# Last two items of a routed mixture kept on chip: one-hot sums into PSUM in place of the scatter through DRAM

## The chip, the cores and the metric

One core of one Trainium2 chip runs the kernel; there is no communication. The metric is the device time of one execution in microseconds (us). Engines are named as in the profile: PE (TensorE matmul) and PEld (its weight loads), DVE (VectorE), ACT (ScalarE), POOL (GpSimd) and SP (SyncE, which only issues transfers here). A line number as L946 is that of the kernel before.

## The reference

One layer of a decoder trunk for 256 prompt tokens and 8 sample tokens (264 rows of 1024 numbers, f32). A token mixer comes first; it gives the residual stream `x`. What matters here is the channel mixer and the end:

```python
h = rmsnorm(x, norm2_g) * (1.0 + sc2) + sh2
x = x + gt2 * moe(h, ...)        # gt2: one row for the prompt, one row per sample token
y = rmsnorm(x, final_norm_g)
```

`moe` routes each token to 4 of 32 experts. For an expert `e` it computes `hh = h @ w_in[e] + b_in[e]`, a clamped gated activation `act` of it, and adds `comb[:, e] * (act @ w_out[e] + b_out[e])` to the token's sum. Each expert has 12 MB of f32 weights, 403 MB in all.

## The kernel before

The token mixer runs first and leaves the residual stream turned round in SBUF, as `xT`: 128 channels by 8 blocks by 264 tokens. The router's results give a list of *items*: an item is up to 32 routed rows (`SLOTS`) of one expert. The number of items depends on the data; with these inputs there are 49 for 32 experts, 0 to 48. The last item is the only one of expert 31, the last but one belongs to expert 30.

**The weights.** SP streams each expert's weights in six chunks of 2 MB, j = 0 to 3 of `w_expert_in` and 4, 5 of `w_expert_out`, into six buffers (`moe_ring`, whose first three are called `ring`). The loop at L484 to L488 waits until the expert before has used chunk j for the last time (`chunk_used[j]`) and issues the next expert's chunk j.

**One item on PE** (the loop at L968 to L983): `biases`, `hidden(0)`, `turn_hidden` of the item before, `hidden(1)`, `outward` of the item before, `gather` of the item after, `hidden(2)`, `hidden(3)`, `turn_gathered` and `pick` for the item after. So an item's second half runs inside the next item's first half, and the last item's second half behind the loop (L984 to L987). `gather` (L891) takes the 32 rows from `rows` by one-hot matmuls, `hidden` (L922) multiplies by a chunk of `w_expert_in`, `turn_hidden` transposes the activation, `outward` (L946) multiplies by chunks 4 and 5. `hidden`, `gather` and `outward` have weights of 32 columns and write four column groups side by side, 32 partitions each. A matmul of f32 shows as two pieces in the trace. Instructions of one engine run strictly in the order written.

**The other engines per item.** DVE makes the one-hot matrices (`choose`, L1517), adds the shift to the gathered rows (L1526), and makes the activation (L1536 to L1545). ACT copies PSUM to SBUF, and `take_outward` (L1158) writes the expert's result, scaled by the router's weight, into `ostage`, 32 rows, in four pieces. POOL (`scatter`, L1680) copies the rows' token numbers, sets the next item's bias column, and adds `ostage` to the rows of `moe_rows` in DRAM by an indirect accumulating DMA; it waits until that has landed before the next.

**The end.** SP waits until the last scatter has landed (L493) and reloads all of `moe_rows` as `y_in`, three row tiles of 128, 128 and 8 tokens (L496). Meanwhile `rows_turned_back` (L873) transposes `xT` to rows and ACT copies them to `x1_rows`, and PE spreads the gates `gt2` over the partitions (L991, L993). DVE then makes `y = y_in * gates + x1_rows` in two passes per tile (L1557, L1558), ACT squares and sums it (L1192), and a root, a reciprocal and a product with `final_norm_g` (L1568) give the rows that SP stores (L500):

```python
            sp.wait_ge(rows_free, items + 1)
            for t, (t0, n) in enumerate(TILES):
                sp.dma_start(y_in[t][0:n], moe_rows[t0:t0 + n]).then_inc(rows_in[t], 16)
```

## Time and profile before

| | |
|---|---|
| time, median of 3 runs | 1532.75 us (1530.69 to 1534.96) |
| the profiled execution's own time | 1529.73 us |
| its span, first to last instruction | 1528.0 us |
| PE busy, share of the span | 82% |
| DVE, ACT, POOL | 23%, 20%, 12% |
| moved by DMA | 534.38 MB, mean 350 GB/s |

The profile shows one execution. Busy shares are averages over stages with different limits, so the stages have to be read one by one. The token mixer takes about the first 520 us; the experts' loop runs from there to the last chunk's use; what follows is the end described above.

### The profile page before, as it was taken

To read this page: it belongs to the slowest core of one execution; us is meant where nothing else is said; L and a number is where in the kernel's file an instruction comes from. 1 tells how busy PE (TensorE), PEld (TensorE's weight loads), DVE (VectorE), ACT (ScalarE), POOL (GpSimd) and SP (SyncE) were. 2 spreads that over 40 slices of the span, in tenths; PEclk is the share of its full clock that TensorE was granted. 3 is DMA by queue.
4 is the path that set the end of the run, shared out by engine and by line. 5 is a ranking of instruction groups with operands and counts; after the bars stand their busy time and mean duration, and the time that the engine had idled before them with its cause. 6 is when DMAs were issued, how large, how long until landed. Compare 5 with 4: busy or idle time off the path is not lost.

```text
span 1528.0 us, 27699 instructions
## 1 busy us (share of the span) xinstructions
PE 1259.7 (82%) x10935; PEld 692.7 (45%) x10936; DVE 356.3 (23%) x756; ACT 307.9 (20%) x638; POOL 183.5 (12%) x300
## 2 busy tenths in 40 slices
PE   6999999999999789999954698496969666954694
PEld 3777887767887434444421243132423222421241
DVE  1023113333631322222211122121222112211123
ACT  3100122442100222222211122121212111211123
POOL 0240100100180001111000011000100000100010
PEclk9999999999999899999987699797989888987697
DMA  9876734999555388799999999999999999999994
GB/s 367 303 286 227 267 111 149 386 371 402 184 179 226 139 342 338 285 419 421 415 427 427 425 412 423 425 419 426 415 418 411 429 423 416 417 429 426 422 411 170
DMA packets 76681, 534.38 MB, mean 350 GB/s; under 512 B 6428, under 2 KB 7540, under 8 KB 49793
## 3 DMA queue, kind: packets, MB, share of 16 engines
q1 hardware_dynamic: 67330, 503.47, 80.5%
q0 software_dynamic: 8928, 29.54, 6.0%
q10 hardware_dynamic: 391, 0.93, 0.2%
q8 instruction: 22, 0.36, 0.1%
q14 instruction: 10, 0.08, 0.0%
HBM read 508.38 MB, written 28.09 MB: 351 GB/s over the span
## 4 chain that ended last, share of the span: by engine, by line
PE 56%; DMA 40%; DVE 2%; SPq 1%; issue 1%; ACT 0%; DVEq 0%; ACTq 0%; POOL 0%; POOLq 0%
DMA ring<-in_w_expert_in_dram 21%; PE ps L754 16%; PE ps L922 12%; DMA moe_ring<-in_w_expert_out_dram 11%; PE ps L946 9%; DMA moe_ring<-in_w_expert_in_dram 5%; PE ps L511 2%; PE ps L891 2%; PE ps L796 2%; PE ps L837 2%; PE ps L803 2%; PE ps L783 2%; DMA ring<-in_w_in_dram 1%; DMA ring<-in_w_ada_dram 1%; PE ps L558 1%; PE ps L637 1%
## 5 line engine op out<-in xcount | busy, mean ns | idle before, releaser
L922 PE MATMUL ps<-ring,xgT 128*32 128x512 f32 x2352 | 318.7, 664 | 179.0 <-DMA ring<-in_w_expert_in_dram 178.5
L754 PE MATMUL ps<-hT,ring 128*128 128x264 f32 x1152 | 268.8, 391 | 6.1 <-DMA ring<-in_w_in_dram 4.7
L754 PEld LDWEIGHTS ps<-hT,ring 128*128 128x128 f32 x1152 | 218.5, 192 | 59.4 <-issue 14.6
L922 PEld LDWEIGHTS ps<-ring,xgT 128*32 128x32 f32 x2352 | 66.2, 116 | 318.3 <-DMA ring<-in_w_expert_in_dram 185.5
L946 PE MATMUL ps<-moe_ring,actT 128*32 128x256 f32 x3136 | 181.7, 380 | 4.7 <-DMA moe_ring<-in_w_expert_out_dram 4.2
L1526 DVE TENSOR_TENSOR xg<-ps,sh_q 128x256 f32<-128x256 f32 x49 | 20.8, 425 | 554.9 <-PE ps L891 554.9
L1164 ACT ACTIVATE ostage<-ps,slots_w 32x256 f32<-32x256 f32 x196 | 91.6, 467 | 285.9 <-PE ps L946 284.1
L946 PEld LDWEIGHTS ps<-moe_ring,actT 128*32 128x32 f32 x3136 | 99.3, 110 | 86.1 <-issue 18.0
L922 PE MATMUL ps<-moe_ring,xgT 128*32 128x512 f32 x784 | 93.7, 595 | 21.3 <-DMA moe_ring<-in_w_expert_in_dram 21.3
L891 PE MATMUL ps<-rows,picked 128*32 128x256 f32 (+1 forms) x1200 | 81.8, 386 | 1.3 <-DVE picked L1481 1.3
L1156 ACT COPY actT<-ps 128x256 f32<-128x256 f32 x49 | 18.3, 373 | 306.7 <-PE ps L511 306.7
L1678 POOL CAST bias_sel<-ct 96x32 bf16 x49 | 10.2, 208 | 545.9 <-PE ps L922 290.5
L1536 DVE TENSOR_SCALAR glu_g<-ps 64x512 f32<-64x512 f32 x49 | 33.5, 683 | 178.8 <-PE ps L922 178.8
L1688 POOL DMA_INDIRECT moe_rows<-ostage,slot_u x49 | 65.7, 1342 | 35.4 <-issue 34.5
L1147 ACT COPY lin<-ps 64x512 f32<-64x512 f32 x49 | 28.5, 582 | 179.2 <-PE ps L922 179.2
L922 PEld LDWEIGHTS ps<-moe_ring,xgT 128*32 128x32 f32 x784 | 22.9, 109 | 87.2 <-DMA moe_ring<-in_w_expert_in_dram 45.0
L891 PEld LDWEIGHTS ps<-rows,picked 128*32 128x32 f32 (+1 forms) x1200 | 33.4, 108 | 39.6 <-issue 20.6
L511 PEld LDWEIGHTS ps<-ct,act 64*128 64x128 f32 x196 | 27.2, 211 | 52.9 <-issue 52.9
L1517 DVE TENSOR_SCALAR picked<-ct,item_base,rankm 128x128 f32<-128x128 f32 x147 | 42.2, 343 | 25.4 <-issue 25.4
L1683 POOL COPY slot_u<-slots_u 128x1 uint32 x49 | 9.1, 185 | 299.0 <-ACT ostage L1164 299.0
L1267 DVE COPY projT<-ps 128x264 f32<-128x264 f32 x20 | 8.7, 433 | 129.6 <-PE ps L754 129.5
L899 PEld LDWEIGHTS ps<-slot_v,picked 128*128 128x128 f32 x300 | 37.9, 193 | 2.0 <-issue 1.2
(285 smaller groups left out, 1135.3 us busy)
## 6 DMA issues: line engine op xcount, KB each, us to landing
ring<-in_w_expert_in_dram SPq DMA_DIRECT2D x96, 2048.0 KB, 12.3
moe_ring<-in_w_expert_out_dram SPq DMA_DIRECT2D x64, 2048.0 KB, 12.0
moe_ring<-in_w_expert_in_dram SPq DMA_DIRECT2D x32, 2048.0 KB
ring<-in_w_in_dram SPq DMA_DIRECT2D x18, 2048.0 KB, 12.1
ring<-in_w_ada_dram SPq DMA_DIRECT2D x12, 2048.0 KB, 8.7
ring<-in_state_ret_dram SPq DMA_DIRECT2D x8, 1024.0 KB, 10.8
vslot<-in_state_ret_dram SPq DMA_DIRECT2D x8, 1024.0 KB, 10.8
out_dram<-ring POOLq DMA_DIRECT2D x8, 1024.0 KB, 9.1
```

Of the source, the lines that this page charges most:

```text
L511: return nc.tensor.transpose(out, in_, ident[0:in_.shape[0], 0:in_.shape[0]])
L754: mm = nc.tensor.matmul(ps[:, j, 0:T], ring[s][:, k, j * P:(j + 1) * P], hT[:, k, :], start=(k == 0), stop=(k == KC - 1))
L783: mm = nc.tensor.matmul(ps[:, bank, 0:T], a[:, k, m * P:(m + 1) * P], projT[:, Q0 + k, :], start=(k == 0), stop=(k == KC - 1))
L796: mm = nc.tensor.matmul(ps[:, bank, 0:T], b0[:, k, m * P:(m + 1) * P], projT[:, V0 + k, :], start=(k == 0), stop=False)
L891: mm = nc.tensor.matmul(side(6, g)[:, 0:QUARTER], picked[0:n, t, 0:SLOTS], rows[0:n, t, g * QUARTER:(g + 1) * QUARTER], start=(t == 0), st ...
L899: mm = nc.tensor.matmul(ps[:, 5, 0:2], picked[:, t, :], values, start=(t == 0), stop=(t == 2))
L922: mm = nc.tensor.matmul(side(0, g), xgT[:, a, j * SLOTS:(j + 1) * SLOTS], w[:, a, g * COL:(g + 1) * COL], start=False, stop=(j == 3 and a ...
L946: mm = nc.tensor.matmul(side(2, g)[:, 0:QUARTER], actT[:, a, h * SLOTS:(h + 1) * SLOTS], w[:, a, g * QUARTER:(g + 1) * QUARTER], start=Fal ...
L1164: mv = nc.scalar.activation(ostage[:, g * QUARTER:(g + 1) * QUARTER], ps[side, 2, 0:QUARTER], ACT.Copy, scale=slots_w[side, bass.ds(q, 1)])
L1517: ts(picked[:, t, :], const("slot"), item_base[:, bass.ds(q, 1)], rankm[:, t, bass.ds(e, 1)], ALU.add, ALU.is_equal).then_inc(picked_ready, 1)
L1536: ts(glu_g[:], ps[0:2 * SLOTS, 0, :], LIMIT, None, ALU.min).then_inc(glu_ready, 1)
L1688: pool.indirect_dma_start(out=moe_rows, out_offset=bass.IndirectOffsetOnAxis(ap=slot_u[0:SLOTS, 0:1], axis=0), in_=ostage[:], in_offset=No ...
```

## The change

The sum over experts, times the gate, plus the residual stream is now built in PSUM, in banks 4 to 7 for the prompt's 256 rows (`ACC`; bank 4 + g holds the columns 256 g to 256 g + 255 of both row tiles) and in banks 0 and 1 for the 8 sample rows.

- **Begun in the loop.** PE's loop is cut in two at item 24 (`BEGIN_AT`). Between the halves `sums_begun` writes zeros to the four banks and adds `xT`, turned to rows by matmuls with the identity.
- **Items up to the third-last** are scattered to DRAM as before. When the scatter of the third-last has landed and the last `gather` has run (its rows' buffer is `y_in`'s now), POOL, no longer SP, reloads `moe_rows`: two prompt tiles and the sample rows in four column pieces. DVE multiplies the two tiles by the gates and PE adds them to the banks (`rows_added`).
- **The last two items** (`final - 1` and `final`) are not scattered. ACT scales all 128 partitions of `outward`'s result in one operation (`take_scaled`), DVE multiplies by the gates (`gate_outward`), and `combine` adds it: eight matmuls of 32 weight rows each, with a one-hot matrix `slot_rows` from slot to token, row group g into bank 4 + g. A ninth does the sample rows, into bank 2, which DVE adds to `sample_sum`.
- **The last item** is written out behind the loop, with its own order on PE, DVE and ACT.
- **The gates** are loaded in the layouts needed, by nine DMAs on POOL behind `g_final`.
- To free banks 4 to 7, `gather` and `pick` write bank 1 and `turn_hidden` bank 3; the counts of the router go to bank 6. `last_i` holds the last item's number.
- **The end.** Squares and the last product read the sums from PSUM. `x1_rows`, `rows_turned_back`, the spreading of the gates, the last two scatters and DVE's passes L1557 and L1558 are gone. The order of the finish on DVE is a little changed.

```diff
@@ SP, behind the loop over experts
-            items = sp.value_load(cum_i[0:1, E - 1:E], min_val=E, max_val=ITEMS)
-            for j in range(2):
-                sp.wait_ge(chunk_used[j], items)
-                sp.sem_inc(paced, 1)
-            sp.wait_ge(rows_free, items + 1)
-            sp.sem_inc(paced, 1)
-            for t, (t0, n) in enumerate(TILES):
-                sp.dma_start(y_in[t][0:n], moe_rows[t0:t0 + n]).then_inc(rows_in[t], 16)
@@ PE, new functions
+            def sums_begun():
+                for g in range(SIDES):
+                    nc.tensor.matmul(ps[:, ACC + g, :], zero_h[:, 0:P], zero_h[:], start=True, stop=False)
+                    for t in range(2):
+                        for k in range(2):
+                            nc.tensor.matmul(ps[:, ACC + g, t * QUARTER + k * P:t * QUARTER + (k + 1) * P], xT[:, 2 * g + k, t * P:(t + 1) * P], ident, start=False, stop=False)
+
+            def rows_added():
+                pe.wait_ge(sum_fed, FED_ROWS)
+                for t in range(2):
+                    for g in range(SIDES):
+                        nc.tensor.matmul(ps[:, ACC + g, t * QUARTER:(t + 1) * QUARTER], ident, y_in[t][:, g * QUARTER:(g + 1) * QUARTER], start=False, stop=False)
+
+            def combine(last):
+                pe.wait_ge(sum_fed, FED_LAST if last else FED_OUT)
+                for t in range(2):
+                    for g in range(SIDES):
+                        slots = slice(SLOTS * g, SLOTS * (g + 1))
+                        mm = nc.tensor.matmul(ps[:, ACC + g, t * QUARTER:(t + 1) * QUARTER], slot_rows[slots, t * P:(t + 1) * P], gated[slots], start=False, stop=last and t == 1)
+                mm.then_inc(combined, 1)
+                nc.tensor.matmul(ps[0:SIDES * TS, 2, QUARTER:2 * QUARTER], slot_samples[:], out_rows[:], start=True, stop=True).then_inc(combined, 1)
@@ PE, behind the loop
-            rows_turned_back(0, 3)
-            turn_hidden(items - 1)
-            outward(items - 1, last, True)
...
+            with pe.Fori(1, BEGIN_AT) as q:
+                item(q)
+            sums_begun()
+            with pe.Fori(BEGIN_AT, final) as q:
+                item(q)
...
+            biases(final)
+            pe.wait_ge(xgT_ready, final + 1)
+            hidden(0, last)
+            turn_hidden(final - 1)
+            hidden(1, last)
+            outward(final - 1, before)
+            hidden(2, last)
+            hidden(3, last)
+            rows_added()
+            combine(False)
+            turn_hidden(final)
+            pe.wait_ge(sum_fed, FED_SAMPLES)
+            outward(final, last)
+            pe.wait_ge(hidden_taken, 2 * final + 4)
+            pe.sem_inc(paced, 1)
             for h in range(2):
+                nc.tensor.matmul(ps[0:TS, h, :], zero_h[:, 0:TS], zero_h[:], start=True, stop=False)
+            for k in range(KC):
+                nc.tensor.matmul(ps[0:TS, k // 4, (k % 4) * P:(k % 4 + 1) * P], xT[:, k, TP:T], ident, start=False, stop=False)
+            combine(True)
+            pe.wait_ge(sum_fed, FED_ALL)
+            for g in range(SIDES):
+                mm = nc.tensor.matmul(ps[0:TS, g // 2, (g % 2) * QUARTER:(g % 2 + 1) * QUARTER], ident[0:SIDES * TS, TS * g:TS * (g + 1)], sample_sum[:], start=False, stop=(g % 2 == 1))
+            mm.then_inc(combined, 1)
@@ ACT
+            def take_scaled(q):
+                act_e.wait_ge(chunk_used[5], q + 1)
+                act_e.wait_ge(slots_taken, SLOT_STEPS * q + SLOT_STEPS)
+                nc.scalar.activation(out_rows[:], ps[:, 2, 0:QUARTER], ACT.Copy, scale=slots_w[:, bass.ds(q, 1)]).then_inc(eo_taken, 1)
...
+            take_hidden(final - 1)
+            take_scaled(final - 1)
+            squash(final, True)
+            take_hidden(final)
+            take_scaled(final)
@@ DVE, ahead of dues_ready
+            dve.wait_ge(moe_cleared, 32)
+            step(nc.vector.memset(zero_h[:], 0.0))
+            step(ts(last_i[:], ps[:, 6, E:1 + E], -1.0, None, ALU.add))
             dve.sem_inc(dues_ready, 1)
@@ DVE, behind the loop
+            spread_slots(final - 1)
+            dve.wait_ge(gates_in, 16 * 2 * SIDES)
+            dve.wait_ge(late_in, 32)
+            dve.wait_ge(rows_in, 16 * (2 + SIDES))
+            for t in range(2):
+                tt(y_in[t][:], y_in[t][:], gate_all[:], ALU.mult).then_inc(sum_fed, 1)
+            gate_outward(final - 1)
+            make_act(final)
+            dve.wait_ge(combined, SUM_NEXT)
+            step(tt(sample_sum[:], sample_sum[:], ps[0:SIDES * TS, 2, QUARTER:2 * QUARTER], ALU.add))
+            dve.sem_inc(sum_fed, 1)
+            spread_slots(final)
+            gate_outward(final)
...
+            dve.wait_ge(combined, SUM_SAMPLES)
+            step(tt(sample_sum[:], sample_sum[:], ps[0:SIDES * TS, 2, QUARTER:2 * QUARTER], ALU.add))
+            tt(sample_sum[:], sample_sum[:], gate_sample[:], ALU.mult).then_inc(sum_fed, 1)
             variance(0)
-            add_rows(2)
             variance(1)
             finish_rows(0)
+            finish_rows(1)
             variance(2)
-            finish_rows(1)
             finish_rows(2)
@@ POOL, behind the load of g_final, and behind its loop
+            pool.dma_start(gate_all[:], kept_rows[1, 0:1].broadcast_to([P, D])).then_inc(late_in, 16)
+            for g in range(SIDES):
+                cols = slice(g * QUARTER, (g + 1) * QUARTER)
+                pool.dma_start(gate_side[SLOTS * g:SLOTS * (g + 1)], kept_rows[1, 0:1, cols].broadcast_to([SLOTS, QUARTER])).then_inc(gates_in, 16)
+                pool.dma_start(gate_sample[TS * g:TS * (g + 1)], kept_rows[1, 1:NB, cols]).then_inc(gates_in, 16)
...
-            with pool.Fori(1, items) as q:
+            with pool.Fori(1, final) as q:
...
-            scatter(items - 1, None)
+            last = pool.value_load(item_i[0:1, bass.ds(final, 1)], min_val=0, max_val=E - 1)
+            pool.wait_ge(xg_ready, final + 1)
+            pool.sem_inc(paced, 1)
+            for t in range(2):
+                pool.dma_start(y_in[t][:], moe_rows[t * P:(t + 1) * P]).then_inc(rows_in, 16)
+            for g in range(SIDES):
+                pool.dma_start(sample_sum[TS * g:TS * (g + 1)], moe_rows[TP:T, g * QUARTER:(g + 1) * QUARTER]).then_inc(rows_in, 16)
+            pool.wait_ge(eo_taken, final + 1)
+            pool.sem_inc(paced, 1)
+            bias_column(bias_out, last, out_bias_ready)
```

## Rows read from the trace of the kernel before

**Rows 1.** Windows: us, busy (x) of PE, PEld, DVE, ACT, POOL, clock, DMA share, GB/s.
```profile
542.00:558.00 16.00, 12.88 (x162) 5.16 (x150) 3.88 (x10) 5.11 (x9) 1.12 (x4) 1.00 1.01 426
560.00:633.00 73.00, 71.75 (x865) 31.52 (x862) 19.41 (x50) 19.14 (x40) 9.43 (x20) 1.00 0.69 270
633.00:1501.00 868.00, 651.14 (x7296) 268.82 (x7296) 165.65 (x426) 165.48 (x346) 78.84 (x168) 0.87 1.00 420
1501.00:1528.00 27.00, 6.80 (x40) 1.91 (x40) 11.44 (x16) 7.32 (x16) 1.53 (x2) 0.59 0.24 83
```

**Rows 2.** Chain of waits, start of the loop and end: start us, us, what.
```profile
542.95 15.48 DMA moe_ring<-in_w_expert_in_dram
...
1507.17 3.41 DMA moe_rows<-ostage,slot_u
...
1510.72 3.28 DMA y_in<-moe_rows
...
1524.44 1.27 DVE y_out L1568
```

**Rows 3.** Timeline of the end: start us, us, engine line op [idle before <-releaser].
```profile
1495.83 0.67 PE L511 MATMUL ps<-ct,act 64*128 64x64 f32 x4 [0.42 <-DVE act L1545]
...
1497.05 1.93 PE L946 MATMUL ps<-moe_ring,actT 128*32 128x256 f32 x32 [0.33 <-ACT actT L1156]
...
1501.43 1.93 PE L946 MATMUL ps<-moe_ring,actT 128*32 128x256 f32 x32 [0.99 <-DMA moe_ring<-in_w_expert_out_dram]
...
1503.90 1.91 ACT L1164 ACTIVATE ostage<-ps,slots_w 32x256 f32<-32x256 f32 x4 [2.77 <-PE ps L946]
...
1514.13 1.22 DVE L1557 TENSOR_TENSOR y_out<-y_in,ps 128x1024 f32<-128x1024 f32 x1 [10.51 <-DMA y_in<-moe_rows]
...
1516.64 1.06 ACT L1192 ACTIVATE y_sq<-y_out 128x1024 f32<-128x1024 f32 x1 [9.32 <-DVE y_out L1558]
1517.61 0.19 ACT L1192 ACTIVATION_READ_ACCUMULATOR y_sq<-y_out 128x1 f32 x1
```

**Rows 4.** Timeline, POOL's loads and bias columns, and PE's first use.
```profile
535.60 0.56 POOL L1673 DMA_DIRECT2D g_final<-in_final_norm_g_dram  x1 [13.05 <-DVEq L1511]
...
544.16 0.40 PE L915 MATMUL ps<-bsplit,bias_sel 96*32 96x512 bf16 x4 [0.83 <-DVEq L1540]
...
1486.97 0.21 POOL L1678 CAST bias_sel<-ct 96x32 bf16 x1 [9.26 <-issue]
```

**Rows 5.** Timeline, PE behind the items' tables.
```profile
533.23 0.29 PEld L870 LDWEIGHTS ps<-item_due,ct 32*128 32x128 f32 x2 [1.49 <-issue]
```

**Rows 6.** Page, part 5: busy, mean ns of one | idle before.
```profile
L754 PE MATMUL ps<-hT,ring 128*128 128x264 f32 x1152 | 268.8, 391 | 6.1 <-DMA ring<-in_w_in_dram 4.7
```

**Rows 7.** Instructions of L891, 520 to 946 us: ns, first and last start.
```profile
L891 PE MATMUL ps<-rows,picked x600: 374/379/636, 524.0 to 945.1; 128*32 128x256 f32 x100, 8*32 8x256 f32 x50
```

**Rows 8.** Timeline, PE and PEld: wait for a chunk, `outward`, weight loads.
```profile
963.16 3.56 PE L922 MATMUL ps<-ring,xgT 128*32 128x512 f32 x16 [11.36 <-DMA ring<-in_w_expert_in_dram]
...
1483.59 3.64 PE L946 MATMUL ps<-moe_ring,actT 128*32 128x256 f32 x64
...
1493.20 0.76 PEld L899 LDWEIGHTS ps<-slot_v,picked 128*128 128x128 f32 x6
```

**Rows 9.** DMA queues, 539.5 to 546.5 us: packets, MB, share of 16 engines.
```profile
q1 hardware_dynamic: 165, 2.38, 80.9%
q0 software_dynamic: 144, 0.52, 18.5%
```

**Rows 10.** DMA issues of the whole trace: xcount, KB each, us to landing.
```profile
g_final<-in_final_norm_g_dram POOLq DMA_DIRECT2D x1, 512.0 KB, 11.3
```

**Rows 11.** DMA queues, 1480.9 to 1484.8 us, one scatter.
```profile
q0 software_dynamic: 48, 0.13, 17.0%
```

**Rows 12.** Windows behind two waits of PE (columns as in rows 1).
```profile
963.16:966.40 3.24, 3.24 (x16) 0.59 (x16) 0.00 (x0) 0.00 (x0) 0.00 (x0) 0.50 1.02 435
...
1445.67:1454.50 8.83, 8.25 (x44) 2.31 (x48) 0.00 (x0) 0.37 (x1) 0.21 (x1) 0.50 1.00 427
```

More of the change, by code:

```diff
@@ L239, in trunk_kernel @@
         top[0] = v_at + 14848
-        x1_rows = new("x1_rows", [P, 3, D])
+        gate_side = new("gate_side", [P, QUARTER])
+        last_i = new("last_i", [P, 1], I32)
+        gate_sample = new("gate_sample", [SIDES * TS, QUARTER])
+        out_rows = new("out_rows", [P, QUARTER])
+        gated = new("gated", [P, QUARTER])
+        slot_rows = new("slot_rows", [P, TP])
+        slot_samples = new("slot_samples", [P, SIDES * TS])
+        sample_sum = new("sample_sum", [SIDES * TS, QUARTER])
+        slot_f = new("slot_f", [P, 1])
+        zero_h = new("zero_h", [P, COL], BF16)
+        gate_all = new("gate_all", [P, D])
+        assert top[0] <= v_at + 27136
+        top[0] = v_at + 27136
         gate_rows = new("gate_rows", [NB, D])
@@ L869, in items_due @@
                 pe.wait_ge(dues_ready, 1)
-                nc.tensor.matmul(ps[:, 5, P:P + ITEMS + 1], ones[0:E], item_due[:], start=True, stop=True)
-                nc.tensor.matmul(ps[:, 5, 2 * P:2 * P + ITEMS + 1], item_nb[:], item_due[:], start=True, stop=True).then_inc(dues_summed, 1)
-            def rows_turned_back(first, end):
-                for g in range(first, end):
-                    t, half = g // 2, g % 2
-                    t0, n = TILES[t]
-                    if g >= 3:
-                        pe.wait_ge(x1_copied, g - 2)
-                    for k in range(4):
-                        mm = turn(ps[0:n, (1, 6, 7)[g % 3], k * P:(k + 1) * P], xT[:, 4 * half + k, t0:t0 + n])
-                    mm.then_inc(x1_turned, 1)
+                nc.tensor.matmul(ps[:, 1, DUES:DUES + ITEMS + 1], ones[0:E], item_due[:], start=True, stop=True)
@@ L967, in _, with item @@
             turn_gathered(1)
-            with pe.Fori(1, items) as q:
+            def item(q):
                 before = pe.value_load(item_i[0:1, bass.ds(q - 1, 1)], min_val=0, max_val=E - 1)
@@ L1149, in squash @@
                 act_e.sem_inc(hidden_taken, 1)
-                take_gathered(q + 1)
+                if not last:
+                    take_gathered(q + 1)
                 act_e.wait_ge(glu_ready, q + 1)
@@ L1167, in _ @@
             take_gathered(0)
-            def take_rows(first, end):
-                for g in range(first, end):
-                    t, half = g // 2, g % 2
-                    n = TILES[t][1]
-                    act_e.wait_ge(x1_turned, g + 1)
-                    nc.scalar.copy(x1_rows[0:n, t, half * COL:(half + 1) * COL], ps[0:n, (1, 6, 7)[g % 3], :]).then_inc(x1_copied, 1)
+            def take_scaled(q):
+                act_e.wait_ge(chunk_used[5], q + 1)
+                act_e.wait_ge(slots_taken, SLOT_STEPS * q + SLOT_STEPS)
+                nc.scalar.activation(out_rows[:], ps[:, 2, 0:QUARTER], ACT.Copy, scale=slots_w[:, bass.ds(q, 1)]).then_inc(eo_taken, 1)
             act_e.wait_ge(moe_cleared, 32)
             act_e.wait_ge(routes_ready, 1)
-            items = act_e.value_load(cum_i[0:1, E - 1:E], min_val=E, max_val=ITEMS)
+            final = act_e.value_load(last_i[0:1, 0:1], min_val=E - 1, max_val=ITEMS - 1)
             squash(0)
-            with act_e.Fori(1, items) as q:
+            with act_e.Fori(1, final) as q:
                 take_hidden(q - 1)
@@ new lines, in _, with spread_slots @@
+            with dve.Fori(0, final) as q:
+                after = dve.value_load(item_i[0:1, bass.ds(q + 1, 1)], min_val=0, max_val=E - 1)
+                dve.wait_ge(slots_ready, q + 1)
+                choose(q + 1, after)
+                take_gathered(q + 1)
+                make_act(q)
+                take_slots(q + 1, bass.ds(q + 1, 1))
+            def spread_slots(q):
+                step(cp(slot_f[:], slots_u[:, bass.ds(q, 1)]))
+                for g in range(SIDES):
+                    side = slice(SLOTS * g, SLOTS * (g + 1))
+                    ts(slot_samples[side, TS * g:TS * (g + 1)], const("iota")[side, 0:TS], float(TP), slot_f[side], ALU.add, ALU.is_equal)
+                ts(slot_rows[:, 0:P], const("iota"), slot_f[:], None, ALU.is_equal)
+                ts(slot_rows[:, P:TP], const("iota"), float(P), slot_f[:], ALU.add, ALU.is_equal).then_inc(sum_fed, 1)
```

113 lines of the change are left out of this document (50 added, 63 removed).

## The prediction

> **What bounds the kernel now.** I read the windows by stage first. From 542 us to 1501 the DMA share is 1.00 but for the stretch 560 to 633 (0.69), and PE is busy for 651 of the 868 us after that: the kernel streams expert weights, and PE waits for them. After 1501 the share is 0.24: a tail of 26.6 us in which nothing streams [rows 1]. The chain of waits then gives the order. It passes through the chunk that SP issues at 542.95 and that lands 15.48 us later, runs on PE to 633 (that is the 0.69), and follows chunks from there on; in the tail it goes through the last accumulating scatter (3.41), the reload of `moe_rows` (3.28) and DVE's passes, the last of them at 1524.44 [rows 2]. The timeline puts sizes on the tail: the last chunk releases PE at 1501.43, `outward` ends at 1503.4, and 24.6 us follow it to the span's end of 1528.0; ACT's four copies take 1.91 of them, DVE's passes over a row tile 1.22 each [rows 3]. So two things can move the time: bytes added to a saturated DMA, at full price, and the path from the last data to the last store.
>
> **The change, part by part.**
>
> *Gates loaded for all rows.* Nine loads on POOL beside `g_final`: 0.52 MB (`gate_all`), 0.13 (`gate_side`), 0.03 (`gate_sample`), 0.69 MB in all. They are issued while the chunk of 542.95 is on the chain and the DMA share is 1.00 [rows 1, 2]. At the 0.42 MB per us of these windows that is 1.7 us, which PE's bound stretch hands on unchanged. The ends: 0, if they slip past that chunk into the stretch with share 0.69, and 2.3, at the rate of the reload now (1.08 MB in 3.3 us). I take 1.7, because `g_final`, issued 7 us earlier on the same queue, moved all its bytes ahead of that chunk's landing. On POOL the nine issues at about 0.56 each put `bias_sel` from 537.2 to 542.2; PE first uses it at 544.16, so they cost nothing [rows 4]. If that slack of 2 us were gone, item 1 would start late by the excess.
>
> *Small moves.* Two more DVE operations stand ahead of `dues_ready`. PE reaches L870 after `hidden(0, 0)`, with only issue before it, so that matmul block covers them [rows 5]; uncovered they cost half a us. The PSUM banks of `gather`, `pick` and `turn_hidden` change, not their count or order.
>
> *`sums_begun`.* Four bf16 zero matmuls and 16 f32 matmuls of 128 columns. A f32 matmul is two pieces; the full-array ones (L754) take 233 ns per piece of 264 columns, so 113 per piece of 128, 3.6 us for 16 matmuls, 4.4 with the zeros, 8.8 at half clock [rows 6]. They run behind item 23. The 25th gather (600 pieces, 24 each) is that item's, at about 944 [rows 7], and PE waits 11.36 us for a chunk before 963.16 [rows 8]. Cost nothing; without that cover 4.4 to 8.8.
>
> *The reload, moved from the tail into the stream.* POOL now loads `y_in` and the sample rows itself, in 6 DMAs, once the scatter of the third-last item has landed. POOL's first work after that landing is now at 1486.97 [rows 4]; I take 1487. The 1.08 MB then compete with the last chunks. How fast? `g_final` is the nearest row: its 0.52 MB were moved between 539.5 and 546.5 (11.3 us from issue to landing), at 18.5% of the engines' time, while SP's queue had 80.9% [rows 9, 10]. At that share 1.08 MB take 3.9 us to begin and 14.5 to run, to 1505.4. The stream would be over before: last chunk at 1501.4, plus 1.08 MB at 0.42 (2.6), less the scatter of the second-last item, now gone (17.0% of 3.9 us, 0.7), is 1503.3 [rows 3, 11]. What is left of the reload then runs alone: it lands at about **1503.7**, with the last chunk. Ends: 1494 (nothing in its way but the start) and 1505.4.
>
> The Trainium skill (DMA: Bandwidth & Descriptors, Queues, rings and completion order) says that an engine switches between queues only after a whole packet, typically 9 to 17 descriptors; the reload has 16 rows per engine and would go through in about two turns. By that rule it would land near 1494; the 18.5% of `g_final`, with 8 rows per engine spread over seven us, does not agree.
>
> *What now hangs on the reload.* DVE works in order, and the two gate products, `gate_outward` and only then `make_act(final)` stand behind `rows_in`. PE has `rows_added` and `combine(False)` ahead of `turn_hidden(final)` and `outward(final)`. Before, that last item's activation was turned at 1495.83, with the last chunk still under way [rows 3]. Now, from 1503.7, plus the 1.7 of the gates, so 1505.4:
> - two products of 1.22: 1507.9 [rows 3].
> - `rows_added`, 8 f32 matmuls of 256 columns, 16 pieces of 226 ns: 3.6 at full clock [rows 6]. PE has then been idle for about 12 us. After waits of 11 us its granted clock was 0.50 for the first 3.3 us in one place and 8.8 in another [rows 12], that is 1.2 of 2.4 GHz. Half of either is lost, 1.7 to 4.4; I take 3.0, between them: 1514.5.
> - `combine(False)`: 8 matmuls of 32 weight rows and 128 columns of weights, one per row group. No row shows four row groups together. Four column groups side by side (L946) need 3.64 us for 64 pieces [rows 8], so 0.9 for 16; one at a time 3.6. I take 2.0, since six weight loads of 128 columns take 0.76 [rows 8], so 16 take 2.0. With the sample matmul (0.45): 1516.9.
> - `turn_hidden` and the copy of `actT`: 1.22, from 1495.83 to 1497.05 [rows 3]: 1518.1. `make_act` runs on DVE beside the longer `rows_added`.
> - `outward`, all 64 pieces, 3.64 [rows 8]: 1521.75. Before this was 1503.4: **18.3 later**.
>
> The Trainium skill (TensorE: Matmul & The Clock Gate, Part 3, on packing small matmuls) lets matmuls of distinct row groups run concurrently. No run here shows it; by it each `combine` takes 0.9 and the whole comes out 2.2 lower.
>
> *The new tail.* After `outward`, PE opens the samples' sum (eight f32 matmuls of 128 columns, 1.8, and two zeros, 0.4), which covers ACT's single scaled copy and DVE's gating; then `combine(True)`, 2.0: 1525.95. ACT squares two row tiles, 1.25 each; the samples' square waits for DVE's two additions (0.4 each, a third of a pass) and four matmuls of 0.45, and ends 4.55 after `combine`. Root, reciprocal and L1568 (1.28) for tile 1 end at 6.25, the samples' own at 8.15: 1534.1. From the last such pass to the span's end it was 2.3 [rows 2, 3]: **1536.4**. That is 14.65 after `outward` instead of 24.6: 9.95 saved, on ACT's copies, POOL, the scatter, the reload and DVE's six passes.
>
> Sum: 1.7 + 16.6 - 9.95 = **+8.4 us**. The profiled execution took 1529.73 (span 1528.0); the median of the runs is 1532.75, 3.0 above. On the median: **1541.2**.
>
> **The rivals.** *Faster: the reload lands early.* If the reload takes the engines in bursts, it lands at 1494 and PE keeps its clock: products to 1496.5, `rows_added` 1500.1, `combine` 1502.5, `outward` 1507.4, 1509.1 with the gates, end 1523.7, 4.3 below now (1528.4); with row groups side by side 1526.2. It decides from a landing before 1494. For it: the rows of the scatter and the reload are few. Against: `g_final`. Chance 0.14, half of it beyond 0.3%. The Trainium skill's rule on packets (DMA: Bandwidth & Descriptors, Queues, rings and completion order) would make this case of it. *In between*, landing near 1498 with the short half-clock stretch: 1536.4 - 5.7 - 1.3, about +1.4, 1534: chance 0.12. *Slower still*: row groups go one at a time (+1.6 twice) and the clock stays low for 8.8 us (+1.4): 1545.8. For it: no row shows the concurrency. Chance 0.19. *The change doesn't do what it says*: the DRAM pass isn't gone, only moved, and hides only if it lands before the last chunk; that is my forecast. Chance 0.55.
>
> **How the numbers follow.** 0.3% is 4.6 us, about what a measurement of this kernel can tell from no change. Slower: 0.55 + 0.19 = 0.74. Same: 0.12 and half of 0.14, 0.19. Faster: 0.07. The range takes in the forecast's bounds (gates 0 to 2.3, clock 1.7 to 4.4, row groups 0.9 to 3.6 twice; all at once +3.2 to +13.6), reaches up to the slower case and down below the middle one: 1532 to 1546.5.
>
> **What would show it.** Right: the chain's end passes through DMA `y_in`, DVE's gate products and `rows_added`, not through the last chunk; the six reloads land 15 us or more after issue; PE's first work after them stands at 0.50; `outward(final)` ends 16 to 20 us later than 1503.4, and 13 to 16 us follow it; the stretch at 633 begins about 1.7 late. Wrong: `rows_added` before the last chunk lands, or `combine` under 1.2 us.

## The result, and the profile after

The changed kernel takes 1540.22 us (median of 4 runs, 1539.19 to 1541.69), the kernel before, run beside it, 1531.72 (4 runs, 1529.45 to 1534.96). The ratio is 1.0055, with a 95% interval from 1.0033 to 1.0076: slower, by some 8.4 us. The profiled execution took 1539.19 us with a span of 1537.4; the profile of before has 1529.73 and 1528.0, so 9.4 us have to be found between the two traces. Of the experiments further down, one execution in four of `rows_in_pairs` (1998.19 us) and one in four of `warm_wait` (2548.07 us) were far slower than the other three, and their medians and ratios leave it out. Line numbers from here on are those of the kernel that the rows belong to.

Windows of the changed kernel, columns as in [rows 1]:

```profile
560.00:637.00 77.00, 72.88 (x873) 31.53 (x872) 19.40 (x50) 19.12 (x40) 9.91 (x21) 1.00 0.68 266
637.00:1507.40 870.40, 649.41 (x7247) 268.21 (x7240) 163.40 (x425) 159.87 (x334) 81.00 (x172) 0.87 1.00 421
1507.40:1537.40 30.00, 18.50 (x150) 11.64 (x150) 12.71 (x27) 6.58 (x14) 0.00 (x0) 0.73 0.10 37
```

The reload has gone into the stretch with a DMA share of 1.00, but the stretch without DMA behind it has not become shorter: 30.0 us, where it was 27.0 [rows 1]. PE is now busy for 18.5 of them instead of 6.8; POOL does nothing more there, and DVE and ACT are busy about as long as before (12.7 and 6.6 us, where it was 11.4 and 7.3). So the tail has gained work on PE and lost little elsewhere, and it starts later.

The chain of waits of the changed kernel, its start and its end (start us, us, what):

```profile
543.89 17.73 DMA moe_ring<-in_w_expert_in_dram
...
1480.36 9.11 DMA moe_rows<-ostage,slot_u
...
1493.70 14.70 DMA sample_sum<-moe_rows
...
1510.94 6.69 PE ps L899 x16
1517.63 1.08 PE ps L906 x16
1518.71 0.55 PE ps L908 x2
...
1520.34 3.66 PE ps L971 x64
1524.00 0.41 PE ps L1034 x2
1524.42 1.75 PE ps L1036 x16
1526.16 1.08 PE ps L906 x16
...
1533.90 1.27 DVE y_out L1636
```

The chunk at 543 takes 17.73 us instead of 15.48 [rows 2]; the gates' loads run beside it, and `gates_early` tests whether they are the cause. At the end no weights stand on the chain any more. It goes from the third-last item's scatter to the reload, whose last piece lands at 1508.4, and then through everything that PE has in line behind it: `rows_added` (L899), `combine` (L906, L908), `turn_hidden`, all of `outward` (L971), the samples, `combine` again. The last chunk of weights was issued at 1491.3 us and took 16.5 us, so it landed near 1507.8, just ahead of the reload's last piece:

```profile
moe_ring<-in_w_expert_out_dram SPq DMA_DIRECT2D x1, 2048.0 KB, 16.5
```

The timeline of the same stretch shows who waits (start us, us, engine line op, and in brackets the idle time before and what ended it):

```profile
1491.01 1.20 POOL L1780 DMA_DIRECT2D y_in<-moe_rows  x2 [9.31 <-issue]
...
1492.16 2.03 POOL L1782 DMA_DIRECT2D sample_sum<-moe_rows  x4
...
1498.56 0.58 ACT L1194 COPY lin<-ps 64x512 f32<-64x512 f32 x1 [6.62 <-PE ps L949]
1508.53 2.36 DVE L1619 TENSOR_TENSOR y_in<-y_in,gate_all 128x1024 f32<-128x1024 f32 x2 [21.84 <-DMA sample_sum<-moe_rows]
...
1510.94 6.69 PE L899 MATMUL ps<-y_in,ct 128*128 128x256 f32 x16 [12.43 <-DVE y_in L1619]
1511.14 0.67 DVE L1580 TENSOR_SCALAR glu_g<-ps 64x512 f32<-64x512 f32 x1
...
1517.57 1.15 PE L906 MATMUL ps<-gated,slot_rows 32*128 32x256 f32 x16
```

The last item's hidden values are ready at 1498.5, and ACT takes its part at 1498.56. DVE takes its own at 1511.14, the first operation of `make_act(final)`, because the two products stand ahead of it and wait for the reload. PE is idle for 12.43 us. The granted clock behind that wait, from the windows:

```profile
1500.00:1508.40 8.40, 0.00 (x0) 0.00 (x0) 0.00 (x0) 0.00 (x0) 0.00 (x0) 0.50 0.76 314
...
1511.00:1517.50 6.50, 6.50 (x16) 5.01 (x16) 2.51 (x5) 0.63 (x1) 0.00 (x0) 0.54 0.00 0
1517.60:1524.00 6.40, 6.17 (x92) 3.63 (x92) 1.94 (x8) 0.37 (x1) 0.00 (x0) 1.00 0.00 0
```

No engine does anything between 1500 and 1508.4, and `rows_added` then runs at a granted clock of 0.54.

### The profile page after: what moved, and what is told of

Its sections match the earlier page's. It is cut to its first block, busy times and chain, and to the rows that moved or that the text cites. A ratio compares the mean times of both kernels' runs of the same rounds, so it can differ in the third digit from the quotient of the medians.

```text
span 1537.4 us, 27746 instructions
## 1 busy us (share of the span) xinstructions
PE 1269.7 (83%) x10984; PEld 702.6 (46%) x10986; DVE 355.9 (23%) x768; ACT 301.6 (20%) x625; POOL 187.7 (12%) x310
## 4 chain that ended last, share of the span: by engine, by line
PE 57%; DMA 39%; SPq 1%; DVE 1%; issue 1%; ACT 1%; POOL 0%; POOLq 0%; DVEq 0%; ACTq 0%
DMA ring<-in_w_expert_in_dram 22%; PE ps L769 16%; PE ps L949 12%; PE ps L971 9%; DMA moe_ring<-in_w_expert_out_dram 8%; DMA moe_ring<-in_w_expert_in_dram 4%; PE ps L526 2%; PE ps L918 2%; PE ps L811 2%; PE ps L852 2%; PE ps L818 2%; PE ps L798 2%; DMA ring<-in_w_ada_dram 2%; DMA ring<-in_w_in_dram 1%; PE ps L573 1%
## 5 line engine op out<-in xcount | busy, mean ns | idle before, releaser
L971 PE MATMUL ps<-moe_ring,actT 128*32 128x256 f32 x3136 | 182.6, 382 | 2.7 <-DMA moe_ring<-in_w_expert_out_dram 2.3
L1212 ACT ACTIVATE ostage<-ps,slots_w 32x256 f32<-32x256 f32 x188 | 87.8, 467 | 279.8 <-PE ps L971 278.0
L971 PEld LDWEIGHTS ps<-moe_ring,actT 128*32 128x32 f32 x3136 | 100.0, 111 | 85.2 <-issue 19.0
L1580 DVE TENSOR_SCALAR glu_g<-ps 64x512 f32<-64x512 f32 x49 | 33.4, 682 | 176.2 <-PE ps L949 176.2
L1113 ACT ACTIVATE outer<-ps,projT 128x512 f32<-128x512 f32 x64 | 38.7, 695 | 0.0
## 6 DMA issues: line engine op xcount, KB each, us to landing
ring<-in_w_expert_in_dram SPq DMA_DIRECT2D x96, 2048.0 KB, 12.3
moe_ring<-in_w_expert_out_dram SPq DMA_DIRECT2D x64, 2048.0 KB, 12.3
```

Of the source, the lines that this page charges most:

```text
L971: mm = nc.tensor.matmul(side(2, g)[:, 0:QUARTER], actT[:, a, h * SLOTS:(h + 1) * SLOTS], w[:, a, g * QUARTER:(g + 1) * QUARTER], start=Fal ...
L1113: nc.scalar.activation(outer[:, n % 2, c, :], ps[:, 4 + n % 2, :], ACT.Copy, scale=projT[:, K0 + 2 * h + c, TP + b:TP + b + 1]).then_inc(o ...
L1212: mv = nc.scalar.activation(ostage[:, g * QUARTER:(g + 1) * QUARTER], ps[side, 2, 0:QUARTER], ACT.Copy, scale=slots_w[side, bass.ds(q, 1)])
L1580: ts(glu_g[:], ps[0:2 * SLOTS, 0, :], LIMIT, None, ALU.min).then_inc(glu_ready, 1)
```

## The experiments

Nine kernels were run. All times are beside runs of the kernel before on the same chip. Two measures separate the places in the trace. **The tail** is the time from the start of the last `gather` (that of item 48) to the end of the span. **The early stretch** is the time from the start of the second `gather` to that of the fourth, within which the gates' loads fall. `act_and_gates`, `early_samples`, `best_b` and `best_c` each build on the one before. The runs of before had medians of 1532.03 us beside `gates_early`, `rows_in_pairs`, `act_first` and `warm_wait`, 1531.46 beside these last four and 1532.80 beside `small_gates_late`.

| kernel | median us | ratio to before, 95% | span | last `gather` starts | tail | early stretch |
|---|---|---|---|---|---|---|
| before | 1531.72 | | 1528.0 | 1472.74 | 55.3 | 30.8 |
| the change | 1540.22 | 1.0055 (1.0033 to 1.0076) | 1537.4 | 1476.73 | 60.7 | 33.3 |
| `gates_early` | 1536.26 | 1.0034 (1.0017 to 1.0052) | 1534.1 | 1473.34 | 60.8 | 30.7 |
| `small_gates_late` | 1539.64 | 1.0045 (1.0031 to 1.0060) | 1537.1 | 1476.49 | 60.6 | 32.1 |
| `rows_in_pairs` | 1538.02 | 1.0055 (1.0035 to 1.0075) | 1534.6 | 1475.64 | 59.0 | 33.6 |
| `warm_wait` | 1542.07 | 1.0074 (1.0054 to 1.0094) | 1538.9 | 1478.52 | 60.4 | 32.7 |
| `act_first` | 1532.81 | 1.0005 (0.9994 to 1.0016) | 1524.1 | 1472.07 | 52.0 | 33.4 |
| `act_and_gates` | 1529.64 | 0.9981 (0.9971 to 0.9992) | 1530.8 | 1478.30 | 52.5 | 30.8 |
| `early_samples` | 1526.21 | 0.9969 (0.9957 to 0.9981) | 1520.4 | 1470.53 | 49.9 | 28.6 |
| `best_b` | 1525.60 | 0.9960 (0.9945 to 0.9974) | 1523.4 | 1474.59 | 48.8 | 30.8 |
| `best_c` | 1523.88 | 0.9943 (0.9925 to 0.9960) | 1526.2 | 1478.57 | 47.6 | 30.9 |

The start of the last `gather` differs by 8 us between single executions, also where the edit doesn't touch it, so a span alone decides little; the tail and the medians agree with each other.

**`gates_early`: the nine gate loads put some 70 us earlier, behind the clearing of `moe_rows`.** This kernel, `small_gates_late` and the four from `act_and_gates` on also place the buffers `out_rows` and `gated` ahead of the gates' buffers.

```diff
             pool.wait_ge(moe_cleared, 32)
+            pool.dma_start(gate_all[:], kept_rows[1, 0:1].broadcast_to([P, D])).then_inc(late_in, 16)
+            for g in range(SIDES):
+                cols = slice(g * QUARTER, (g + 1) * QUARTER)
+                pool.dma_start(gate_side[SLOTS * g:SLOTS * (g + 1)], kept_rows[1, 0:1, cols].broadcast_to([SLOTS, QUARTER])).then_inc(gates_in, 16)
+                pool.dma_start(gate_sample[TS * g:TS * (g + 1)], kept_rows[1, 1:NB, cols]).then_inc(gates_in, 16)
             pool.sem_inc(rows_free, 1)
...
             pool.dma_start(g_final[:], final_norm_g.unsqueeze(0).broadcast_to([P, D])).then_inc(late_in, 16)
-            pool.dma_start(gate_all[:], kept_rows[1, 0:1].broadcast_to([P, D])).then_inc(late_in, 16)
-            for g in range(SIDES):
...
             final = pool.value_load(last_i[0:1, 0:1], min_val=E - 1, max_val=ITEMS - 1)
```

> The changed kernel with the nine gate loads issued on POOL at about 470 us, when moe_rows has been cleared and the DMA engines have room, instead of at 537 us. Theory (the gate loads delay a chunk of the saturated stream, and PE hands the delay on): the third gather, 3.3 us late against the kernel before, is then under 1 us late, and the whole is 1.7 to 2.5 us shorter than the changed kernel, about 1538. Rival (the early delay comes of something else, as the second loop or the moved PSUM banks): no difference, 1540.2.

The early stretch falls from 33.3 to 30.7 us, which is that of before, and the median by 4.0 us, more than the 1.7 to 2.5 expected. PE's timeline of before, of the change and of this kernel, the third and the fourth `gather`:

```profile
553.70 1.61 PE L891 MATMUL ps<-rows,picked 128*32 128x256 f32 x24
...
570.20 1.61 PE L891 MATMUL ps<-rows,picked 128*32 128x256 f32 x24
```

```profile
556.97 1.61 PE L918 MATMUL ps<-rows,picked 128*32 128x256 f32 x24
...
573.65 1.61 PE L918 MATMUL ps<-rows,picked 128*32 128x256 f32 x24
```

```profile
553.06 1.61 PE L918 MATMUL ps<-rows,picked 128*32 128x256 f32 x24
...
569.92 1.61 PE L918 MATMUL ps<-rows,picked 128*32 128x256 f32 x24
```

So the loads do cost at the place where the prediction put them, and the tail, unchanged at 60.8, is not touched by them. The table bears it out: the four traces of kernels with all nine loads behind `g_final` have 32.7 to 33.6 us, four of the five with the loads put earlier 30.7 to 30.9 (the fifth 28.6). The price is some 2.5 us in the traces. The medians give more, 4.0 us here and 3.2 between `act_first` and `act_and_gates`; what makes that difference, if it isn't noise, stays open.

**`small_gates_late`: only the load of `gate_all` put earlier.** The eight small loads stay behind `g_final`.

```diff
             pool.wait_ge(moe_cleared, 32)
+            pool.dma_start(gate_all[:], kept_rows[1, 0:1].broadcast_to([P, D])).then_inc(late_in, 16)
...
-            pool.dma_start(gate_all[:], kept_rows[1, 0:1].broadcast_to([P, D])).then_inc(late_in, 16)
             for g in range(SIDES):
```

> The change with only the 0.52 MB of the whole gate row loaded early; the eight small loads (0.16 MB, 160 pieces of 1 KB, a quarter of the bytes but more than half of the pieces) stay behind the load of the last norm's weights. From the second gather to the fourth, four traces with all nine loads there took 32.7 to 33.6 us and before took 30.8. Theory, by bytes: 0.6 of the 2.5 us remain, so 31.4. Rival, by pieces: 1.4 remain, so 32.2. Third: the eight issues or a wait, not the transfers, make the delay, so 33.3, as with all nine. In the time: 2 to 3 us below the change by the first, 1 to 2 by the second, nothing by the third.

The early stretch was 32.1 us, nearest to the count by pieces; the median is 0.6 us below the change's, with overlapping intervals. One trace with a spread of 0.9 among its like can't separate 1.4 from 0.6 for sure. It suggests that the small loads, a quarter of the bytes, carry an unexpectedly large part of the delay (1.3 of 2.5 us in this trace). Whether that holds, and its cause, stay open.

**`rows_in_pairs`: two neighbouring rows per partition, so that the prompt's reload is one transfer of 8 KB per partition.** `slot_rows`, `sums_begun` and the final stores follow the new order of tokens.

```diff
-            for t in range(2):
-                pool.dma_start(y_in[t][:], moe_rows[t * P:(t + 1) * P]).then_inc(rows_in, 16)
+            pool.dma_start(y_pair[:], moe_rows[0:TP].rearrange("(p t) d -> p (t d)", t=2)).then_inc(rows_in, 16)
```

> The changed kernel with tokens dealt to the row tiles in pairs (tile t holds tokens 2p+t), so that the reload is one transfer with 8 KB per partition instead of two with 4 KB. Theory (on each engine every piece of the reload waits for one 16 KB piece of the stream, so the number of pieces sets its length): the reload takes about 12 us from issue to landing instead of 17.4, outward of the last item ends about 5 us earlier, and the time is about 1535. Rival (the two queues share by bytes, or the reload ends with the stream whatever its pieces): it lands at the same time, 1540.

DMA issues of the change and of this kernel (KB each, median us from issue to landing):

```profile
y_in<-moe_rows POOLq DMA_DIRECT2D x2, 512.0 KB, 13.3
sample_sum<-moe_rows POOLq DMA_DIRECT2D x4, 8.0 KB, 14.8
```

```profile
y_in<-moe_rows POOLq DMA_DIRECT2D x1, 1024.0 KB, 12.3
sample_sum<-moe_rows POOLq DMA_DIRECT2D x4, 8.0 KB, 13.7
```

All of the prompt's rows now land 12.3 us after their issue (of the change's two tiles the slower took 14.9), but DVE's one wait also covers the four small sample loads behind them. The products start at 1506.86, 17.6 us after the issue at 1489.30, where the change has 17.5. A miss in the time: the ratio is the change's. But how the two queues share shows in the packets that each moved (packets, MB, share of 16 engines), from 1496 to 1500 us of the change and from 1494 to 1500 us of this kernel:

```profile
q1 hardware_dynamic: 91, 1.34, 78.5%
q0 software_dynamic: 89, 0.36, 22.1%
```

```profile
q1 hardware_dynamic: 108, 1.64, 63.7%
q0 software_dynamic: 109, 0.88, 35.0%
```

Here q1 is SP's stream of weights and q0 POOL's queue with the reload. Both move about the same number of pieces, whatever their size: beside the stream's pieces of some 15 KB, the reload's share is 22% with pieces of 4 KB and 35% with 8 KB. So the theory's mechanism is borne out, and the sharing by bytes is not; what the theory left out is the sample loads' 1 KB pieces, which queue up behind.

**`warm_wait`: 52 matmuls of zeros on PE ahead of `rows_added`, so that PE isn't idle in its wait.** They write a bank that nothing reads.

```diff
             hidden(3, last)
+            pe.wait_ge(slots_taken, SLOT_STEPS * final + SLOT_STEPS)
+            for _ in range(52):
+                nc.tensor.matmul(ps[:, 1, :], zero_h[:, 0:P], zero_h[:], start=True, stop=True)
             rows_added()
```

> The changed kernel with 52 bf16 matmuls of zeros into a free PSUM bank between hidden(3) of the last item and rows_added, so that PE is busy while it waits for the reload. Theory (rows_added took 6.7 us because the granted clock had fallen to half): it takes 3.6 to 3.9 us at full clock and the time falls by 3, to 1537. Rival (its weight loads bound it, 16 of 0.4 us, whatever the clock): 6.7 us again, 1540.

Windows of this kernel, columns as above: the zeros, the gap, `rows_added`:

```profile
1500.00:1511.30 11.30, 11.30 (x56) 4.97 (x52) 0.02 (x1) 0.58 (x1) 0.00 (x0) 1.00 0.73 301
1511.30:1513.70 2.40, 0.06 (x2) 0.01 (x1) 2.40 (x3) 0.00 (x0) 0.00 (x0) 1.00 0.00 0
1513.70:1519.10 5.40, 5.40 (x20) 4.20 (x20) 2.57 (x5) 0.63 (x1) 0.00 (x0) 0.68 0.00 0
```

Also a miss. The zeros hold the clock at 1.00, but they end at 1511.36, PE waits until 1513.69 for the products, and behind that gap `rows_added` has a mean granted clock of 0.68 in spite of the zeros. It took 5.41 us instead of 6.69, and the median is no better. The 5.41 can't be put down to the zeros either: in the same order without them the 16 pieces took this long in `gates_early`, `small_gates_late` and `rows_in_pairs`:

```profile
1508.46 5.91 PE L899 MATMUL ps<-y_in,ct 128*128 128x256 f32 x16 [10.98 <-DVE y_in L1619]
```

```profile
1512.13 5.17 PE L899 MATMUL ps<-y_in,ct 128*128 128x256 f32 x16 [14.97 <-DVE y_in L1619]
```

```profile
1509.27 5.54 PE L901 MATMUL ps<-y_in,ct 128*128 128x256 f32 x16 [13.03 <-DVE y_in L1622]
```

So this run doesn't price the clock; the next shows the same pieces at the full one.

**`act_first`: the last item's activation, turning and `outward` ahead of the work that waits for the reload.** On PE `combine(False)` and `outward(final)` come first; on DVE the products come behind `make_act(final)`; the semaphore's numbers follow. The second-last item's part of the sample rows is now ready before the reload; DVE copies it to `xg` and adds it to `sample_sum` behind the products.

```diff
@@ PE
-            rows_added()
             combine(False)
             turn_hidden(final)
...
+            rows_added()
             combine(True)
@@ DVE
-            dve.wait_ge(late_in, 32)
-            dve.wait_ge(rows_in, 16 * (2 + SIDES))
-            for t in range(2):
-                tt(y_in[t][:], y_in[t][:], gate_all[:], ALU.mult).then_inc(sum_fed, 1)
             gate_outward(final - 1)
             make_act(final)
...
             spread_slots(final)
+            dve.wait_ge(late_in, 32)
+            dve.wait_ge(rows_in, 16 * (2 + SIDES))
+            for t in range(2):
+                tt(y_in[t][:], y_in[t][:], gate_all[:], ALU.mult).then_inc(sum_fed, 1)
```

> The changed kernel with another order of the same work: on DVE the last item's activation ahead of the wait for the reload, on PE combine of the second-last item, turn_hidden and outward of the last ahead of rows_added. Theory (the loss is the last item's outward queued behind the reload, 20 us late): outward ends about 2 us after the last chunk, near 1509.5, rows_added runs from about 1511, and the end is 8 to 11 us earlier, 1529 to 1532, about the time of the kernel before. Rival (the loss is the bytes added to the stream, which ends 6 us later): the last chunk still bounds it, 2 us gained at most, 1538.

Its timeline, the last half of `outward`, the products and `rows_added`:

```profile
1503.38 3.44 PE L971 MATMUL ps<-moe_ring,actT 128*32 128x256 f32 x32 [4.08 <-DMA moe_ring<-in_w_expert_out_dram]
...
1504.21 2.36 DVE L1625 TENSOR_TENSOR y_in<-y_in,gate_all 128x1024 f32<-128x1024 f32 x2 [6.33 <-DMA sample_sum<-moe_rows]
...
1508.91 3.72 PE L899 MATMUL ps<-y_in,ct 128*128 128x256 f32 x16
```

Windows of the two stretches of PE, columns as above:

```profile
1503.40:1506.80 3.40, 3.40 (x33) 1.58 (x34) 2.59 (x3) 0.00 (x0) 0.00 (x0) 0.55 0.00 0
1508.90:1512.60 3.70, 3.70 (x21) 3.00 (x20) 0.00 (x0) 0.15 (x1) 0.00 (x0) 1.00 0.00 0
```

The same loads and bytes, only another order, and the median falls by 7.4 us to that of before, a little less than the 8 to 11 expected and far more than the rival's 2; the tail falls from 60.7 to 52.0. The chunk's landing is again what PE waits for, the products lie beside the second half of `outward`, and `rows_added` takes 3.72 us for the same 16 pieces, at a granted clock of 1.00 in its window. So the low clock cost `rows_added` 3.0 us of its 6.69 in the trace of the change, and 1.5 to 2.2 us in the other four traces of that order. Not all of that is gained: the half of `outward` behind the idle time of 4.08 us now has the low clock (0.55) and takes 3.44 us, where it took 1.93 before [rows 3]. The rest of the gain is the work that no longer stands behind the reload.

**`act_and_gates`: `act_first` with the loads of `gates_early`.** Its edit is the two diffs of those kernels together.

> The order of act_first and the early gate loads of gates_early in one kernel. If the two costs are separate (the loads push the start of the stream, the order lengthens the tail), the savings against after add: 7.4 and 4.0 us, some 11.4 together, to about 1529 us. The rival is that the earlier stream brings the end of the stream and the reload closer together, so that the reload, not the stream, ends the tail: then only the larger saving remains, about 1532 to 1533, and the row products start more than 2 us after the last half of outward has begun.

1529.64 us, and a ratio of 0.9981: the two savings add (10.6 us of the 11.4 expected), and the tail is that of `act_first`. In this trace the products start at 1510.46, only 0.4 us after the landing of the last chunk has released the last half of `outward` at 1510.10, where the rival had more than 2.

**`early_samples`: the samples' opening matmuls moved ahead of `outward(final)`, where PE would later wait for the last chunk.**

```diff
             turn_hidden(final)
+            pe.wait_ge(hidden_taken, 2 * final + 4)
+            pe.sem_inc(paced, 1)
+            for h in range(2):
+                nc.tensor.matmul(ps[0:TS, h, :], zero_h[:, 0:TS], zero_h[:], start=True, stop=False)
+            for k in range(KC):
+                nc.tensor.matmul(ps[0:TS, k // 4, (k % 4) * P:(k % 4 + 1) * P], xT[:, k, TP:T], ident, start=False, stop=False)
             pe.wait_ge(sum_fed, FED_SAMPLES)
             outward(final, last)
-            pe.wait_ge(hidden_taken, 2 * final + 4)
-            pe.sem_inc(paced, 1)
-            for h in range(2):
...
             rows_added()
```

> act_and_gates with the two zero matmuls and the eight transposing matmuls of the sample rows moved ahead of outward of the last item, where PE waits for the last chunk. Theory: their 2.3 us leave the path behind outward, so 2 us less than act_and_gates, about 1527, if the products of the reloaded rows are done when outward ends. Rival: the products end only about when outward ends or later, then rows_added waits for DVE and the gain is under 1 us.

Its timeline, `rows_added`:

```profile
1505.32 3.72 PE L899 MATMUL ps<-y_in,ct 128*128 128x256 f32 x16 [1.16 <-DVE y_in L1625]
```

The tail is 2.6 us shorter, the median 3.4 lower. `rows_added` does wait for the products, by 1.16 us, as the rival had it, but the gain is not under 1 us. Part of the tail's difference lies in the two executions: the last half of `outward` took 2.77 us at a mean granted clock of 0.69 in the trace of `act_and_gates`, and 1.93 us here.

**`best_b`: with the paired reload, and a semaphore of its own for the sample loads.**

```diff
-            dve.wait_ge(rows_in, 16 * (2 + SIDES))
+            dve.wait_ge(rows_in, 16)
             for t in range(2):
                 tt(y_in[t][:], y_in[t][:], gate_all[:], ALU.mult).then_inc(sum_fed, 1)
-            step(tt(sample_sum[:], sample_sum[:], xg[0:SIDES * TS], ALU.add))
             gate_outward(final)
+            dve.wait_ge(samples_in, 16 * SIDES)
+            step(tt(sample_sum[:], sample_sum[:], xg[0:SIDES * TS], ALU.add))
```

> early_samples with the reload of the prompt rows as one transfer of 8 KB per partition and a wait of its own, so that DVE's products don't wait for the four sample loads behind it. Theory: the pair lands about 12 us after its issue, 2 to 3 us ahead of the sample loads, the products end before outward does, and rows_added follows outward without a gap: 0 to 2 us less than early_samples, about 1526. Rival: the sample loads, now last, hold up the sample sum instead, and the time is that of early_samples.

The products start at 1501.28, 13.3 us after the issue at 1488.00, where `early_samples` has 18.1, and end before the last half of `outward` begins at 1506.46. The tail is 1.1 us shorter; the medians, 0.6 us apart, can't tell the two kernels from one another.

**`best_c`: with `rows_added` between the two halves of `outward(final)`.**

```diff
                 for h in range(2):
+                    if h and mid:
+                        mid()
                     pe.wait_ge(moe_loaded[4 + h], e * 16 + 16)
...
-            outward(final, last)
+            outward(final, last, rows_added)
...
-            rows_added()
             combine(True)
```

> best_b with rows_added between the two halves of the last item's outward instead of behind it. Theory: where the pair has landed and been multiplied before the last chunk lands, its 3.7 us lie in PE's wait for that chunk and the tail is shorter by up to 3.7 us, about 1523 to 1524. Rival: the products come after the last chunk's landing, then the second half of outward waits for DVE, rows_added may run at half clock, and the time is that of best_b or 1 to 3 us longer.

Its timeline, `rows_added`, the last half of `outward` and `combine(True)`:

```profile
1507.78 3.72 PE L902 MATMUL ps<-y_in,ct 128*128 128x256 f32 x16
...
1511.43 1.93 PE L976 MATMUL ps<-moe_ring,actT 128*32 128x256 f32 x32
...
1514.58 1.15 PE L909 MATMUL ps<-gated,slot_rows 32*128 32x256 f32 x16 [1.22 <-DVE gated L1615]
```

PE goes from `rows_added` to `outward` without a wait. The ratio is 0.9943, with an interval from 0.9925 to 0.9960: faster than the kernel before by some 8 us, and by some 16 than the change. From `best_b` it can't be told apart for sure, since the two intervals overlap. `rows_added` is not all hidden: its 3.72 us shorten the tail by 1.2. The two traces show why: in `best_b` PE's wait for the last chunk was 2.55 us, so no more than that could be filled, and `combine(True)` now waits 1.22 us for ACT's scaling and DVE's gating, which had run beside `rows_added`.

## Why the prediction was right

The forecast was 1541.2 us, in the range 1532.0 to 1546.5; 1540.22 was measured. It came about as forecast: the DRAM pass is not gone but moved, it lands with the last chunk, and more PE work hangs on it than before; `act_first` shows that this order, and not the added bytes, makes most of the loss. That the number came so near is in part luck. In the sum for the span errors of +3.1 and -2.1 us partly cancel. And the forecast put the median 3.0 us above the profiled execution, as in the kernel before; for the change it was 1.0, so the span came out 1.0 us longer than forecast and the median 1.0 us lower. Going through the sum, with 1536.4 forecast for the span and 1537.4 found:

- **The gates' loads, 1.7 us, bounds 0 and 2.3: too small.** The traces give some 2.5 us, which is above the upper bound too (that bound, worked out at the reload's rate of 1.08 MB in 3.3 us, would be 2.1). What was wrong is the price by bytes at the rate of the whole stream; the one trace of `small_gates_late` suggests that the eight small loads weigh more than their bytes. In the profiled execution the reload is issued at 1491.01, 4.0 later than 1487 (2.3 more than forecast); the last `gather` is 4.0 late too, so in this execution all of it comes down the stream. What exceeds 2.5 us is within the differences between single executions.
- **`dues_ready` and `sums_begun`, nothing: borne out.** `sums_begun` runs from 955.5 to 959.9, 4.4 us as worked out, and PE's wait for the chunk behind it shrinks from 11.36 [rows 8] to 7.33 us:

```profile
955.52 1.05 PE L893 MATMUL ps<-ct,xT 128*128 128x128 f32 x8
...
967.71 3.46 PE L949 MATMUL ps<-ring,xgT 128*32 128x512 f32 x16 [7.33 <-DMA ring<-in_w_expert_in_dram]
```

- **The reload, 16.7 us from first issue to last landing: 17.4.** From 1494.7 to 1507.4 us, in which all its bytes were moved, the two queues shared the engines like this (packets, MB, share of 16 engines):

```profile
q1 hardware_dynamic: 261, 3.72, 68.6%
q0 software_dynamic: 416, 1.08, 21.7%
```

The 18.5% of `g_final` [rows 9] was the right row: 21.7% here, and the last piece landed 0.6 us behind the last chunk of weights, where 0.4 was forecast. The Trainium skill (DMA: Bandwidth & Descriptors, Queues, rings and completion order) would have it through in about two turns; the trace doesn't agree, with the last landing at 1508.4 and not near 1494 (7 us after the issue), and with as many pieces of the stream as of the reload (`rows_in_pairs`). The sign that the six loads land 15 us or more after issue was wrong as put: each takes 11.8 to 14.9, and only the six issues together make 17.4. Two more signs were missed by a little: `outward(final)` ends 20.6 us later than 1503.4, not 16 to 20, and the stretch that began at 633.0 begins at 638.2 on the chain, 5.2 us late in this execution and not 1.7.
- **Two products, 2.5 us: 2.5.** `rows_added` at the low clock, 6.6: 6.7, of which 3.0 is the clock, as taken (`act_first`). The mechanism holds in all five traces of this order, but the other four have 5.2 to 5.9 us, so the exact hit belongs to this execution.
- **`combine`, 2.0 us each (0.9 to 3.6): 1.15**, or 1.08 on the chain. This was one of the signs named for a wrong forecast, and the bounds held it. Row groups do run side by side: 16 pieces in 1.15 us, where 16 pieces of the same width with all rows take 3.72, and eight pieces of 32 rows that share one row group (L1040) take 1.90. The rule of the Trainium skill (TensorE: Matmul & The Clock Gate, Part 3), that matmuls of distinct row groups run concurrently, agrees with the trace. That gives 0.8 and 0.9 us back, so `outward` ends at 1524.0, 2.25 later than forecast and not 3.
- **The new tail, 14.65 us behind `outward`: 13.4.** Of the 1.25 less, 0.9 is `combine`; the finish from `combine` to DVE's last end takes 7.9 instead of 8.15, and the stores 2.2 instead of 2.3.

The errors are +2.3, +0.7, -0.8, -0.1, -0.9 and -0.3, with +0.1 from rounding, and leave +1.0 us. Of the rivals, the early landing didn't come: the two queues shared the engines over the whole stretch. The slower case was half right in the profiled execution, with the clock low for almost all of `rows_added` (6.7 us, between the two stretches of [rows 12]), and wrong on row groups.

What the prediction didn't weigh is that the same change in another order on two engines (`act_first`) is worth 7.4 us, and that with four more moves the idea beats the kernel before by 0.6%.

## What to carry to other kernels

When a load is moved from the tail into a saturated stream, it need not land early: here 1.08 MB took as long as the stream had left. So place its wait, on every engine in the path, behind all work that needs only the stream; the cost of the wrong order was 7.4 us here, in part PE's low clock after the idle time. Larger pieces got the load a larger share beside the stream (35% with 8 KB, 22% with 4 KB). Give loads that are needed at different times a semaphore each, and put small loads where the stream has room, for here they seem to have cost more than their bytes.

## What the runs showed that was not expected

- Four loads of 8 KB each (1 KB pieces) behind a load of 1 MB on the same queue ended 12.8 to 15.2 us after their issue, some 5 us behind the large one's landing (`rows_in_pairs`).
- Beside the saturated stream the POOL queue moved as many pieces as the stream's queue, 89 to 91 with pieces of 4 KB and 109 to 108 with 8 KB, so the size of the pieces set its share (the change, `rows_in_pairs`).
- Eight loads with 0.16 MB in all seem to have held up a stream of 0.42 MB per us for some 1.3 us, not the 0.4 of their bytes (`small_gates_late`, one trace).
- After 11.3 us of matmuls of zeros at a granted clock of 1.00 and an idle time of 2.34 us, the next 5.4 us of matmuls had a mean granted clock of 0.68 (`warm_wait`), about what they had with no zeros and 13.03 us idle (0.66, `rows_in_pairs`): here the work ahead of a short gap didn't keep the clock behind it.
